# K, q and the odd heads of attention's first two steps get buffers of their own and are loaded in the scan stage

## The edit

K's high part of head group 0, q of steps 0 and 1 and their odd heads get three buffers that are allocated in the scan stage, behind that stage's own. Their loads (2 x 576 KB, 4 x 128 KB and 2 x 64 KB) are issued by SyncE in the scan stage between z and the last four rows of ada_w, with semaphores that live across the stages. Attention uses the three buffers as slot 0 of its K ring, slots 0 and 1 of its q ring and its odd-head buffer, and no longer issues those loads.

```diff
 def stage_ssd(...):                                  # gets first_loads
+        early = (sb("early_k", [P, TOK], F32R), sb("early_q", [P, 2, Q_PER_KV, P], F32R),
+                 sb("early_odd", [P, 2, Q_PER_KV // 2, P], F32R))
+        early_k, early_q, early_odd = early
+        early_k_landed, early_q_landed, early_odd_landed = first_loads
+        q_src = queries_of(dram)
...
             sync.dma_start(z[:], dram["z"].rearrange("m p t -> p m t")).then_inc(z_landed, 16)
+            for part in range(2):
+                rows = slice(part * HEAD_DIM, (part + 1) * HEAD_DIM)
+                sync.dma_start(early_k[rows].bitcast(F32), dram["k"][0, 0]).then_inc(early_k_landed, 16)
+            for m in range(2):
+                for part in range(2):
+                    rows = slice(part * HEAD_DIM, (part + 1) * HEAD_DIM)
+                    sync.dma_start(early_q[rows, m].bitcast(F32), q_src[part][m % OWN_TILES, m // OWN_TILES]).then_inc(
+                        early_q_landed[m], 16)
+                sync.dma_start(early_odd[HEAD_DIM:P, m].bitcast(F32),
+                               q_src[0][m % OWN_TILES, m // OWN_TILES][:, 1::2]).then_inc(early_odd_landed[m], 16)
             for k in range(ADA_RING, KD):
...
+    return early
+
+def queries_of(dram):
+    return dram["q"].rearrange("s (g r) d (n t) -> s n g d r t", r=Q_PER_KV, t=P)

 def stage_attention(...):                            # gets early, first_loads
-        k_hi = sb("k_hi", [P, HI_SLOTS, TOK], F32R)
+        early_k, early_q, q_odd = early
+        late_k = sb("k_hi", [P, HI_SLOTS - 1, TOK], F32R)
+        k_hi = [early_k[:]] + [late_k[:, a] for a in range(HI_SLOTS - 1)]
...
-        q = sb("q", [P, Q_SLOTS, Q_PER_KV, P], F32R)
+        late_q = sb("q", [P, Q_SLOTS - 2, Q_PER_KV, P], F32R)
+        q = [early_q[:, 0], early_q[:, 1]] + [late_q[:, a] for a in range(Q_SLOTS - 2)]
...
-        q_odd = sb("q_odd", [P, 2, Q_PER_KV // 2, P], F32R)
...
-            load_q(Step(-2), 2)
-            load_q_odd(0)
-            load_k(0)
-            load_q(Step(-2), 3)
-            load_q_odd(1)
             load_q_shift(0)
             load_k_low(0)
             load_k(1)
```

More of the change, by code:

```diff
@@ L1363, in by_head, with stage_ssd @@
     return x.rearrange("p (h d) -> p h d", d=HEAD_DIM)
-def stage_ssd(nc, sem, io, keep, dram, ys):
+def stage_ssd(nc, sem, io, keep, dram, ys, first_loads):
     f = Factors(keep["own_cols"])
@@ L1862, in _, with stage_attention @@
             dve.wait_ge(ss_done, 1)
-def stage_attention(nc, sem, io, keep, dram, ya, w_raw, w_early, w_landed):
+    return early
+def queries_of(dram):
+    return dram["q"].rearrange("s (g r) d (n t) -> s n g d r t", r=Q_PER_KV, t=P)
+def stage_attention(nc, sem, io, keep, dram, ya, w_raw, w_early, w_landed, early, first_loads):
     HEADS_Q = Q_PER_KV * P
@@ L1918, in stage_attention @@
          read_fold, recip_done, gated_done, o32_done, hi_done, lo_done) = [sem("at_" + x) for x in names]
-        q_landed = [sem(f"at_q_landed{s}") for s in range(Q_SLOTS)]
-        q_shift_landed, q_odd_landed = [[sem(f"at_q_{a}_landed{s}") for s in range(2)] for a in ("shift", "odd")]
-        k_hi_landed, k_lo_landed = [[sem(f"at_k_{a}_landed{g}") for g in range(N_KV)] for a in ("hi", "lo")]
+        early_k_landed, early_q_landed, q_odd_landed = first_loads
+        q_landed = [*early_q_landed, *(sem(f"at_q_landed{s}") for s in range(2, Q_SLOTS))]
+        q_shift_landed = [sem(f"at_q_shift_landed{s}") for s in range(2)]
+        k_hi_landed = [early_k_landed, *(sem(f"at_k_hi_landed{g}") for g in range(1, N_KV))]
+        k_lo_landed = [sem(f"at_k_lo_landed{g}") for g in range(N_KV)]
         gate_landed = [sem(f"at_gate_landed{s}") for s in range(2)]
-        q_src = dram["q"].rearrange("s (g r) d (n t) -> s n g d r t", r=Q_PER_KV, t=P)
+        q_src = queries_of(dram)
         gate_src = dram["gate"].rearrange("(g j) p (n t) -> n g p j t", j=2, t=P)
@@ L1971, in load_q @@
                 for part in range(2):
-                    sync.dma_start(q[part * HEAD_DIM:(part + 1) * HEAD_DIM, s].bitcast(F32),
+                    sync.dma_start(q[s][part * HEAD_DIM:(part + 1) * HEAD_DIM].bitcast(F32),
                                    st.of(q_src[part], d)).then_inc(q_landed[s], 16)
@@ L1984, in load_k @@
                 for rows in (slice(0, HEAD_DIM), slice(HEAD_DIM, P)):
-                    sync.dma_start(k_hi[rows, g % HI_SLOTS].bitcast(F32), dram["k"][0, g]).then_inc(
+                    sync.dma_start(k_hi[g % HI_SLOTS][rows].bitcast(F32), dram["k"][0, g]).then_inc(
                         k_hi_landed[g], 16)
@@ L2126, in score @@
                 bank = ps_s[:, (u % 2) * HEADS_Q:(u % 2 + 1) * HEADS_Q]
-                for k, x, first in ((k_hi[:, st.g % HI_SLOTS], q[:, st.m % Q_SLOTS], True),
+                for k, x, first in ((k_hi[st.g % HI_SLOTS], q[st.m % Q_SLOTS], True),
                                     (k_lo[:, st.g % LO_SLOTS], q_shift[:, st.s], False)):
@@ L2145, in score_for_max @@
                     pe.wait_ge(chunk_top, N_CH * (st.m + 2) + c - 1)
-                for odd, heads in enumerate((q[0:HEAD_DIM, s, 2 * (c // len(CHUNKS))],
+                for odd, heads in enumerate((q[s][0:HEAD_DIM, 2 * (c // len(CHUNKS))],
                                              q_odd[HEAD_DIM:P, st.s, c // len(CHUNKS)])):
@@ L2149, in score_for_max @@
                     last = pe.matmul(ps_max[:, to:to + width], heads,
-                                     k_hi[odd * HEAD_DIM:(odd + 1) * HEAD_DIM, g % HI_SLOTS, key:key + width],
+                                     k_hi[g % HI_SLOTS][odd * HEAD_DIM:(odd + 1) * HEAD_DIM, key:key + width],
                                      start=True, stop=True)
@@ L2556, in build @@
         out_stored = [nc.alloc_semaphore(name=f"out_stored{s}") for s in range(OWN_TILES)]
+        first_loads = (nc.alloc_semaphore(name="early_k_landed"),
+                       [nc.alloc_semaphore(name=f"early_q_landed{m}") for m in range(2)],
+                       [nc.alloc_semaphore(name=f"early_odd_landed{m}") for m in range(2)])
         def sem(name):
@@ L2605, in build @@
         ys = ctx.enter_context(nc.sbuf_tensor("ys", [P, OWN_TILES, 2, WIDTH // P, P], F32R))
-        stage_ssd(nc, sem, io, keep, dram, ys)
+        early = stage_ssd(nc, sem, io, keep, dram, ys, first_loads)
         reuse_semaphores()
@@ L2613, in build @@
         ya = sb("ya", [P, OWN_TILES, 2, WIDTH // P, P], F32R)
-        stage_attention(nc, sem, io, keep, dram, ya, w_raw, w_early, w_landed)
+        stage_attention(nc, sem, io, keep, dram, ya, w_raw, w_early, w_landed, early, first_loads)
         stage_out(nc, sem, io, keep, dram, out, ya, ys, (w_raw, w_lo), w_early, w_landed)
```

## What the kernel has to compute

```python
k_l = axial_rope(rms_norm(k_l.reshape(bsz, L, N_KV_HEADS, HEAD_DIM), k_norm_g))
q_l = axial_rope(rms_norm(q_l.reshape(bsz, L, N_Q_HEADS, HEAD_DIM), q_norm_g))
o_l = blocked_attention(q_l, jnp.concatenate([k_l, k_c], axis=1), jnp.concatenate([v_l, v_c], axis=1))
...
y_l, y_c = bidir_ssd(ssd_c, ssd_l, a_neg, ctx_out)
y_l = y_l + d_skip[:, None] * ssd_l[0]
out_l = merge_heads(o_l, ga_l, y_l.reshape(bsz, L, SSD_WIDTH), z_l, ssd_norm_g, w_out)
new_lat = x_lat + g_l * out_l
```

## Where the time went without the edit

| | |
|---|---|
| time, median of 3 runs | 1035.13 us (1033.99 to 1100.59) |
| profiled execution, span of the slowest core (core 5) | 1035.2 us |
| spans of the 8 cores | 1015.7 to 1035.2 us |
| busy: TensorE, VectorE, ScalarE, GpSimd | 84%, 64%, 36%, 40% |
| scan stage's last VectorE instruction / attention's first load issued | 730.45 us / 732.23 us |
| K head group load (576 KB each), issue to landing, median in 620 to 790 us | 12.8 us |

### One profiled run, no edit

The page is one execution under the profiler, slowest core; times in us unless marked ns, Lnnn a source line. Parts: engine busy times, 40 slices in busy tenths (PEclk is TensorE's granted clock), DMA queues, the critical chain, the costliest instruction groups (busy, mean ns, idle before and its releaser), DMA issues. The chain is left out here.

```text
span 1035.2 us, 11630 instructions; the slowest of 8 cores (1015.7 to 1035.2 us)
## 1 busy us (share of the span) xinstructions
PE 867.1 (84%) x4389; PEld 633.8 (61%) x4389; DVE 664.9 (64%) x686; ACT 370.2 (36%) x636; POOL 411.3 (40%) x255
## 2 busy tenths in 40 slices
PE   4886998869999999999998484678479999999596
PEld 1376898858878888888887453344234343444285
DVE  1268997423676557755676164898387677777683
ACT  2384565232233433343334111011024444445441
POOL 1337653012354225432345206631315666556440
PEclk9978998979999999999999796798569899999799
DMA  7981121242243324342335469740693634000101
GB/s 222 314 248 58 57 72 57 62 131 62 59 122 90 103 66 122 77 122 77 91 89 141 148 199 251 212 157 0 134 207 105 167 110 127 11 11 6 61 21 41
DMA packets 123747, 114.11 MB, mean 110 GB/s; under 512 B 7305, under 2 KB 110633, under 8 KB 122923
## 3 DMA queue, kind: packets, MB, share of 16 engines
q1 hardware_dynamic: 106827, 96.06, 33.6%
q10 hardware_dynamic: 16864, 17.30, 4.9%
HBM read 88.93 MB, written 24.42 MB: 109 GB/s over the span
## 5 line engine op out<-in xcount | busy, mean ns | idle before, releaser
L1202 DVE SCALAR_TENSOR_TENSOR cm_y<-cm_cells,cols,cm_y 128x2336 f32<-128x2336 f32 x40 | 163.7, 4092 | 1.4
L728 PE MATMUL cm_acc<-h_hi,cm_w_hi 128*128 128x512 f32 (+1 forms) x400 | 153.8, 384 | 12.1 <-DVE first_lo L85 7.0
L729 PE MATMUL cm_acc<-h_lo,cm_w_hi 128*128 128x512 f32 (+1 forms) x400 | 151.8, 380 | 0.0
L2282 DVE TENSOR_REDUCE at_top<-at_ps_max 128x2 f32<-128x1024 f32 (+1 forms) x80 | 85.5, 1112 | 57.7 <-PE at_ps_max L2149 57.2
L2238 ACT ACTIVATE at_prob<-at_ps_s 128x512 f32<-128x512 f32 x144 | 80.5, 597 | 112.5 <-PE at_ps_s L2129 111.3
L1143 POOL TENSOR_TENSOR cm_w_lo<-cm_w_raw,cm_w_hi 128x1024 fp32r<-128x1024 f32 x27 | 96.4, 3572 | 24.5 <-ACT cm_w_hi L1011 23.0
L730 PE MATMUL cm_acc<-h_hi,cm_w_lo 128*128 128x512 f32 (+1 forms) x280 | 105.6, 377 | 0.0
L2085 POOL TENSOR_TENSOR at_sum_pool<-at_sum_pool,at_prob 128x1024 f32<-128x1024 f32 x32 | 77.6, 2425 | 68.9 <-ACT at_prob L2238 67.6
L728 PEld LDWEIGHTS cm_acc<-h_hi,cm_w_hi 128*128 128x128 f32 x400 | 79.0, 197 | 26.4 <-DVE first_lo L85 7.4
L729 PEld LDWEIGHTS cm_acc<-h_lo,cm_w_hi 128*128 128x128 f32 x400 | 79.2, 198 | 12.3
L2176 PE MATMUL at_ps_o<-at_prob,at_v 128*64 128x512 f32 x288 | 81.1, 645 | 0.0
(11 more groups left out here) (270 smaller groups left out, 2078.9 us busy)
## 6 DMA issues: line engine op xcount, KB each, us to landing
cm_w_raw<-in_w_in_dram SPq DMA_DIRECT2D x27, 512.0 KB, 5.0
ow_xb<-xb_t SPq DMA_DIRECT2D x10, 1280.0 KB, 12.2
xb_t<-cm_y ACTq DMA_DIRECT2D x10, 1152.0 KB, 5.0
staging<-in_ada_w_dram SPq DMA_DIRECT2D x4, 2048.0 KB, 24.7
x_low<-in_x_t_dram SPq DMA_DIRECT2D x4, 2048.0 KB, 19.3
ou_early_raw<-in_w_out_dram SPq DMA_DIRECT2D x16, 512.0 KB, 7.2
first_w<-in_w_in_dram SPq DMA_DIRECT2D x9, 512.0 KB, 4.8
at_k_hi<-k_t SPq DMA_DIRECT2D x8, 576.0 KB, 10.2
```

The lines of the kernel that those rows point to most:

```text
L728: pe.matmul(bank, w_hi[:, k], h_hi[:, k, tok:tok + width], start=(k == 0), stop=False)
L729: pe.matmul(bank, w_hi[:, k], h_lo[:, k, tok:tok + width], start=False, stop=False)
L1202: dve.scalar_tensor_tensor(out, src[:, k:k + width], tap, out, ALU.mult, ALU.add).then_inc(done, 1)
L2282: dve.tensor_reduce(top[:, r:r + 2, x:x + 1], pair, AX.X, ALU.max).then_inc(chunk_top, 1)
```

## Expected

The prediction took the scan's VectorE, then a DMA (the K head group's load), to bound the kernel where the change acts. 1035.1 us less 9.7 for the gap plus 2 of VectorE waiting gave 1027.4 us, range 1021 to 1034.

## Timing with the edit

New time over old: 0.9909, so faster.

The changed kernel takes 0.9909 of the time before (95% interval 0.988 to 0.9939). On 1035 us that is 9.4 us less, between 6.3 and 12.4. Its median of 12 executions is 1030.26 us beside 1039.6 us for the kernel before in the same comparison; both medians include executions in which the cores of one die ran at a lower clock, and the ratio leaves those out. The difference is clear of noise and under 2%.

What follows compares the result with a forecast made beforehand.

Steps and rivals of the forecast that it cites:

- The gap: Between scan end and attention's first maxima product: only VectorE's constants remain before it, so 9.7 us of waiting go.
- What follows the first product: In attention: V lands near 755 us, not late; VectorE paces the maxima at 1.04 us per chunk, so TensorE's clock costs little.
- The price in the scan: In the scan: 1.83 MB queue ahead of the last four ada_gate loads; 2 us of VectorE waiting for the fifth row.
- this sum of bytes: In the scan's 670 to 695 us: 4.45 MB plus 1.83 MB at 242 GB/s need 26 us, so loads just fit.
- The sum: Whole kernel: 1035.1 us minus 9.7 for the gap plus 2 for the scan wait gives 1027.4 us.
- The slower side: Scan and attention: VectorE stops 10.3 us and TensorE's clock rises no earlier, costing 8 us: 1044 us; over 2% slower: 0.03.

## Afterwards

### Why the prediction was right, and the one term that was too small

**The main cause.** Attention's first product waited for a load that could be issued only after the barrier. With the two K loads, the q and the odd heads of two steps loaded in the scan stage, the time from the scan's last VectorE instruction to TensorE's first product of the maxima fell from a mean of 12.50 us (12.09 to 13.33 by core) to 2.92 us (2.90 to 2.94), and neither of the next two stretches grew: first product to first scores took 22.68 us before and after, scores to output stage 214.5 and 214.0 us. With the buffers moved and the loads left in attention, the gap was 12.56 us and the mean core span 1022.1 us, against 1022.3 before. So it is the time of the loads, not the buffers' place.

**The gap: right.** 9.7 us were forecast, by putting the first product right behind VectorE's constants; 9.6 were measured, and the trace names those constants as the releaser.

**What follows the first product: right.** It was argued that V would still be in time, having fewer bytes ahead of it, and that the pace of the maxima is VectorE's and not TensorE's. V took 17.5 us from issue to landing instead of 22.4 and landed 10.6 us ahead of its first use, and the stretch of the maxima kept its 22.68 us at a granted clock of 0.50. The Trainium skill, "TensorE: Matmul & The Clock Gate", Part 1, says that "the default state is throttled, and activity releases the throttle"; the trace agrees, in that both traces have 0.50, the 1.2 GHz level, from the idle gap through the maxima, and that the granted clock rose only with the scores behind them (a mean of 0.75 over 6 us before, 0.68 over 6.4 us after); the shorter gap didn't bring the higher level sooner.

**The price in the scan: the right mechanism, too small a size.** The prediction saw that 1.83 MB go into SyncE's queue ahead of the last four ada_gate rows, and charged 2 us of VectorE waiting, since a 25 us window had DMA busy at only 0.52 and 4.45 + 1.83 MB would "just fit" at 242 GB/s. Measured: a wait of 4.51 us on the mean core, 2.98 to 6.91. With everything loaded twice, so that only the price is left, the wait was 4.60 us and the kernel 0.44% slower than before, 4.6 us.

The step that failed is this sum of bytes: it gave the DMA engines' time for the loads and put SyncE's own time for issuing them at nothing. The delayed row is the fifth of the eight rows of ada_w that the gate needs. On core 5 of the kernel before, and then on core 0 of the changed one, the issues and VectorE's use of the fifth row read (a group of x4 spans four issues with the waits for a free place in the ring between them):

```profile
670.06 0.69 SPq L1475 DMA_DIRECT2D ow_z<-z_t  x1
670.79 11.72 SPq L1479 DMA_DIRECT2D ow_ada_gate<-in_ada_w_dram  x4
685.42 1.27 DVE L1767 SCALAR_TENSOR_TENSOR ow_squares<-ow_ada_gate,silu_c,ow_squares 128x1024 f32<-128x1024 f32 x1
```

```profile
671.21 0.69 SPq L1480 DMA_DIRECT2D ow_z<-z_t  x1
671.94 2.55 SPq L1483 DMA_DIRECT2D ow_early_k<-k_t  x2
...
679.78 3.88 SPq L1494 DMA_DIRECT2D ow_ada_gate<-in_ada_w_dram  x4
689.69 1.28 DVE L1782 SCALAR_TENSOR_TENSOR ow_squares<-ow_ada_gate,silu_c,ow_squares 128x1024 f32<-128x1024 f32 x1 [3.05 <-DMA ow_ada_gate<-in_ada_w_dram]
```

On the mean of the 8 cores, the fifth row of the kernel before was issued right behind z, took 9.7 us to land and was there 4.9 us before VectorE wanted it. In the changed kernel it was issued 9.7 us later (7.9 to 12.1), the time that SyncE spent on the ten loads, and took 9.5 us to land. So the row's way through the DMA engines became no longer. Its issue came 9.7 us later, less the 4.9 us of slack and 0.2 us of quicker landing, and that is the wait of 4.5 us. Behind the ada_gate rows the same ten loads took SyncE 5.5 us on the mean, and ahead of them 9.6. Even the 5.5 us are more than the slack of 4.9; the other 4 us are issues that took longer in that place.

The average over the window hid that place. The same 25 us of the kernel before in two parts, on core 5, and the 36 us behind them:

```profile
670.00:680.00 10.00, 7.82 (x28) 4.01 (x28) 10.00 (x7) 2.84 (x4) 10.00 (x4) 0.83 0.89 302
680.00:695.00 15.00, 10.58 (x35) 5.75 (x36) 15.00 (x12) 1.15 (x3) 1.07 (x1) 0.89 0.27 96
695.00:731.00 36.00, 31.06 (x142) 21.81 (x140) 28.61 (x32) 5.89 (x10) 3.40 (x1) 0.82 0.00 1
```

The free part was the later one. The loads went in where DMA was busy at 0.89, just ahead of rows of which VectorE wanted the first at 685.42. The room was behind those rows, 36 us of it at 1 GB/s. The Trainium skill, "DMA: Bandwidth & Descriptors", section "Queues, rings and completion order", says that on each DMA engine "descriptors are consumed in ring order". The trace agrees as far as it shows the order: on core 0 of the changed kernel the last early load landed at 688.5 us and the fifth row, issued behind it, at 689.7. But the row's 9.5 us from issue to landing, against 9.7 before, show that its delay arose before its issue, while SyncE was on the ten loads. With the same loads behind the ada_gate rows VectorE waited for none of them.

**The sum.** The terms of the trace give -9.6 + 4.5 = -5.1 us. The mean core gained 1022.3 - 1015.4 = 6.9 us, and the slowest core's time fell by 9.4 us (6.3 to 12.4). The forecast of 7.7 us less lay between, and there luck helped: with the price as it was measured the same sum would have given 1029.9 us, farther from 1035.1 - 9.4 = 1025.7. Why the ratio shows more than the terms stays open. One part may be the timing itself: the 1022.3 and the 1015.4 us come from two comparisons, in which the kernel before had medians of 1033.67 and 1039.6 us. Another may be that some of the wait replaces later ones. The prediction took VectorE to be busy nearly without a gap to the scan's end, but from 695 to 731 us it was busy 28.61 of 36 us, and it waited there for TensorE. The stretch from the first product with an ada_gate row to the scan's end grew by 4.0 us (by 2.6 against a second profile of the kernel before), where the wait was 4.5; with the loads put behind the ada_gate rows the mean core gained 2.1 us more, and with the price alone it lost 3.3. Which core is slowest in an execution also enters the ratio, and no run isolates that. The 1.6 us by which the output stage was shorter in the changed kernel's profile don't come from the change: a second profile of the kernel before had 54.4 us too, where the first had 55.9, with a granted clock of 0.83 over 15 us of it on core 0.

**The slower side: didn't happen.** The prediction's slower case, 1044 us, asked for a VectorE stop of 10.3 us and a clock that rose no earlier than before; the longest stop on a core was 6.9 us, and the stretch of the scores took 214.0 us against 214.5.

### What to carry to other kernels

When a stage's first product waits for a load, and the data are already in DRAM, give the load a buffer that outlives the stage before and issue it there; the gain is the time from barrier to landing less what else the stage must do first, here 12.5 - 2.9 us. Where in the earlier stage it stands in the queue is worth as much thought: put it behind the last load that the stage itself waits for, not merely where the average over the stage shows room, and count the issuing engine's own time, here 9.6 us for ten loads. (No run here issued them from another engine.) Cut the window until the DMA share is flat, and look for the first stretch of near zero.

### What was not expected of the hardware

The issue of the same load took SyncE a very different time from place to place. On core 3, 64 KB of odd heads took 0.60 us behind the ada_gate rows (at 681.38, in the variant with the early loads last) and 4.66 us ahead of them. All ten loads took 5.0 to 6.3 us by core there and 7.8 to 12.0 us here. The bytes outstanding alone don't account for it: by the landing times, 2.3 MB issued earlier had not landed when the issue of 0.60 us began and 2.8 MB when that of 4.66 us did, but also 2.8 MB on core 0, where the same issue took 1.92 us. What sets it stays open. The timeline of SyncE of the changed kernel, core 3:

```profile
663.86 3.25 SPq L1483 DMA_DIRECT2D ow_early_k<-k_t  x2
...
671.24 4.66 SPq L1489 DMA_DIRECT2D ow_early_odd<-q_t  x1
675.95 2.00 SPq L1494 DMA_DIRECT2D ow_ada_gate<-in_ada_w_dram  x4
```

And TensorE's granted clock fell to a mean of 0.83 over 15 us of the output stage, 0.81 in parts of it, on core 0 of one execution of the kernel before, with TensorE busy without a gap; the second profiled execution had 1.00 there (it ran on chip 1; the first one's chip isn't known). Cores 1 to 3 had 0.81 in the same 985 to 995 us of their spans. The output stage of that execution was 1.5 us longer on the mean core than the second's. A mean of 0.83 lies between the 1.2 and the 2.4 GHz level. By the Trainium skill, "TensorE: Matmul & The Clock Gate", Part 1, a current limit takes a die to 13/16 (81.2%) of the full clock and holds it while the load lasts. The stretches at 0.81 agree with the figure, and the four cores at once with the die; the clock was back at 1.00 from 1000 us on with TensorE still busy, which does not agree with the holding. No run here shows what brought it on. A difference of 1.6 us in a stage that the change doesn't touch is worth a second profile of the kernel before.
